# Layer one's decode attention moved between the tiles of the first projection, with keys turned by VectorE

## What was changed

Stage 4 disappears. Its work stands in stage 2, in another form:

- The blocks of the projection are taken kind by kind: all queries (tiles 0 to 23), all keys (24 to 47), all values (48 to 71).
- Six key units (half the batch, one group: 4 x 0.5 MB) are loaded by GpSimd in pieces of 256 columns, 16 DMAs of 128 KB each, so that VectorE's 32x32 transposes (24 of 128x1024, after the tiles in `KT_AT`) leave the keys with 32 of a head's 64 numbers on the partitions. The queries are spread into a zeroed matrix `qx` and are the stationary operand (128x32), the keys move (128 columns): 32 matmuls per unit, after the tiles in `KD_AT`. Logits are 128 rows (4 sequences x 32) wide, keys along the free dimension, so that one softmax needs only VectorE and ScalarE.
- Six value units (4 DMAs of 0.5 MB) are loaded next; the turned probabilities are the stationary operand (128x32), the values move (512 columns): 8 matmuls per unit, after the tiles in `VD_AT`.
- Smaller pieces: the bias of the old keys (L665), the new keys' logits (L677), turning of the probabilities (L683), their spreading for the new values (L689), turning of the result (L697), and VectorE's parts of the same, some of it among the steps of the prompt attention.
- The stores of the new decode rows go out ahead of the prompt's, and ScalarE waits for the first alone; keys have three row buffers. GpSimd's masks don't wait for the stores any more.
- Unchanged: one cache copy behind each weight block on SP's queue. The loads of layer two's cache keep their places.

```diff
+        KD_AT = (24, 25, 35, 38, 45, 48)
+        VD_AT = (55, 56, 60, 62, 66, 69)
@@ SP, w_block
+                if k == B_AIN:
+                    j = j // 4 % 3 * 12 + j // 12 * 4 + j % 4
@@ GpSimd
+            def load_kd(u):
+                if u == 1:
+                    pool.wait_ge(S["biasd_done"], 1)
+                if u >= 2:
+                    pool.wait_ge(S["kd_used"], u - 1)
+                st, g = u // 3, u % 3
+                for j in range(4):
+                    src = t[f"cache_a_win{g}"][0, 4 * st + j].rearrange("(k r) a h d -> k r a (h d)", r=DIL[g][1])[:, 0, 0, :]
+                    for a in range(4):
+                        pool.dma_start(land8[32 * a:32 * a + 32, 4 * (u % 2) + j].rearrange("p (k n) -> p k n", k=4),
+                                       src[:, 256 * a:256 * a + 256].rearrange("(k p) n -> p k n", k=4)).then_inc(d_landed[u % 2], 16)
+            def load_vd(y):
+                if y < 2:
+                    pool.wait_ge(S["kd_used"], 5 + y)
+                else:
+                    pool.wait_ge(S["pvd_done"], y - 1)
+                st, g = y // 3, y % 3
+                for j in range(4):
+                    src = t[f"cache_a_win{g}"][0, 4 * st + j].rearrange("(k r) a h d -> k r a (h d)", r=DIL[g][1])[:, 0, 1, :]
+                    pool.dma_start(land8[:, 4 * (y % 2) + j], src).then_inc(d_landed[y % 2], 16)
-            pool.wait_ge(S["bias_evac"], 10)
-            pool.wait_ge(S["rows_stored"], 16 * 12)
+            pool.wait_ge(S["bias_evac"], 9)
+            pool.wait_ge(S["pnd_ready"], 1)
+            pool.wait_ge(S["pd_turned"], 2)
             for h in range(H):
+                if h == 1:
+                    pool.wait_ge(S["pvd_done"], 5)
...
-            for i in range(2, 2 * NB):
-                load(i)
@@ TensorE
+            def scores_d(x):
+                st, k = x // 3, x % 3
+                if x == 0:
+                    pe.wait_ge(S["qx_ready"], 1)
+                    pe.wait_ge(S["biasd_read"], 1)
+                pe.wait_ge(S["kd_turned"], 4 * (x + 1))
+                if x >= 2:
+                    pe.wait_ge(S["logd_read"], x - 1)
+                for hd in range(8):
+                    for j in range(4):
+                        o = ((k * 4 + j) * 8 + hd) * H
+                        mm = pe.matmul(bk[4 + x % 2][32 * j:32 * j + 32, 0:P], qx_f[:, st, o:o + 32], kd[:, 4 * (x % 2) + j, :, hd, :],
+                                       start=(hd == 0), stop=(hd == 7))
+                mm.then_inc(S["kd_used"], 1)
+            def values_d(y):
+                st, k = y // 3, y % 3
+                pe.wait_ge(d_landed[y % 2], unit_landed(6 + y))
+                pe.wait_ge(S["ptd_ready"], st + 1)
+                ...
+                for x in range(2):
+                    for j in range(4):
+                        mm = pe.matmul(bk[6 + x][32 * j:32 * j + 32, :], PTd[:, st, k, 32 * j:32 * j + 32], land8[:, 4 * (y % 2) + j, 512 * x:512 * x + 512],
+                                       start=(k == 0), stop=(k == NG - 1))
+                mm.then_inc(S["pvd_done"], 1)
@@ TensorE, in the loop over the tiles i of the projection
+                    if i in KD_AT:
+                        scores_d(KD_AT.index(i))
+                    if i in VD_AT:
+                        values_d(VD_AT.index(i))
@@ VectorE
+            KT_AT = (12, 13, 14, 15, 16, 17, 18, 19, 31, 32, 33, 34, 35, 36, 37, 37, 42, 43, 44, 44, 45, 46, 47, 47)
             for i in range(72):
-                g, kind, c = i // 24, i // 8 % 3, i % 8
+                kind, g, c = i // 24, i // 8 % 3, i % 8
...
+                if i in KT_AT:
+                    for n in range(24):
+                        if KT_AT[n] == i:
+                            dve.wait_ge(d_landed[n // 4 % 2], unit_landed(n // 4))
+                            dve.transpose(land8[:, n % 8, :], land8[:, n % 8, :]).then_inc(S["kd_turned"], 1)
@@ VectorE, before the prompt attention
-            dve.wait_ge(S["rows_stored"], 16 * 12)
@@ ScalarE
-                    act.wait_ge(S["rows_stored"], 32 * (r // 8))
+                    act.wait_ge(S["rown_stored"], 16 * (r // 8))
...
-                    act.dma_start(out, src[:, RT - n_t:RT, :]).then_inc(S["rows_stored"], 16)
-                    act.dma_start(t[f"a_win{g}_sample"][0, :, DIL[g][0] - 1, kv].rearrange("b h d -> b (h d)"), rown).then_inc(S["rows_stored"], 16)
+                    act.dma_start(t[f"a_win{g}_sample"][0, :, DIL[g][0] - 1, kv].rearrange("b h d -> b (h d)"), rown).then_inc(S["rown_stored"], 16)
+                    act.dma_start(out, src[:, RT - n_t:RT, :]).then_inc(k_stored[g] if kv == 0 else S["rows_stored"], 16)
+            act.wait_ge(S["rown_stored"], 16 * 6)
@@ TensorE and VectorE: the whole of stage 4 (turn, squares, softmax, L688 to L726; L1213 to L1254) is taken out; what is left of it is
+            dve.wait_ge(S["pt_ready"], 2 * H)
+            dve.wait_ge(S["rown_stored"], 16 * 6)
             for e in range(2):
+                dve.tensor_copy(oT[64 * e:64 * e + 64, :, SEQ:R], pv1[64 * e:64 * e + 64].rearrange("p b c -> p c b")).then_inc(S["oa_ready"], 1)
```

More of the change, by code:

```diff
@@ L51 @@
 W1_DMAS = 16 * 25
[L54 to L55 removed]
+NLA = 388
+NLQ = NLA // 4
 NS = 2
@@ L143, in program @@
         p_landed = [ctx.enter_context(nc.semaphore(f"p_landed{i}")) for i in range(NC)]
+        k_stored = [ctx.enter_context(nc.semaphore(f"k_stored{i}")) for i in range(NG)]
+        d_landed = [ctx.enter_context(nc.semaphore(f"d_landed{i}")) for i in range(2)]
         g_landed = [ctx.enter_context(nc.semaphore(f"g_landed{i}")) for i in range(4)]
@@ L526, in _ @@
                                         rc2[:, 3 * (u % 4):3 * (u % 4) + 3].unsqueeze(2).broadcast_to([P, 3, P]), ALU.mult).then_inc(S["bdiag_ready"], 1)
-            for i in range(2 * NB + 2, len(items)):
+            for i in range(2, len(items)):
                 load(i)
@@ L564, in _ @@
                 mm.then_inc(S["bias_done"], 1)
-            for s in range(NSL4):
-                mm = pe.matmul(bk[5][:, 4 * s * H:4 * (s + 1) * H], oh[:, 1022 + s * P:1022 + (s + 1) * P], table, start=True, stop=True)
-            mm.then_inc(S["bias_done"], 1)
             for rt in range(RT):
@@ new lines, in _ @@
+                    if i in KD_AT:
+                        scores_d(KD_AT.index(i))
+                    if i == 49:
+                        pe.wait_ge(S["qkx_ready"], 1)
+                        pe.wait_ge(S["logd_read"], 5)
+                        for st in range(2):
+                            for k in range(NG):
+                                for j in range(4):
+                                    o = (k * NB + 4 * st + j) * H
+                                    mm = pe.matmul(bk[4][32 * j:32 * j + 32, NG * st + k:NG * st + k + 1], qkx_f[:, o:o + 32], ones[:, 0:1], start=True, stop=True)
+                        mm.then_inc(S["newlog_done"], 1)
@@ new lines, in _ @@
+                    if i == 52:
+                        for st in range(2):
+                            pe.wait_ge(S["pd_ready"], st + 1)
+                            for k in range(NG):
+                                mm = pe.transpose(bk[4 + st][:, k * P:(k + 1) * P], LAd[:, st, k * P:(k + 1) * P], ident[:, :])
+                            mm.then_inc(S["pd_turned"], 1)
+                    if i == 57:
+                        pe.wait_ge(S["pnd_ready"], 1)
+                        for st in range(2):
+                            for k in range(NG):
+                                mm = pe.matmul(bk[4 + st][:, k * P:(k + 1) * P], ones[:, :], pnd[:, NG * st + k, :], start=True, stop=True)
+                        mm.then_inc(S["pnd_done"], 1)
```

390 lines of the change are left out of this document (190 added, 200 removed).

## The computation

```python
DIL_PATTERNS = ((128, 1), (512, 4), (2048, 16))      # window, dilation of the three groups

def dilated_group(q, k, v, q_idx, window, dil, table):
    offs = dil * jnp.arange(window // dil + 1)         # 129 keys: 128 old ones and the new one
    ...
    logits = jnp.einsum('bqhd,bqjhd->bqhj', q, kg) * ATTN_SCALE + bias
    o = jnp.einsum('bqhj,bqjhd->bqhd', (e / s), vg)
    return o, m + jnp.log(s)                           # the three groups are merged by their denominators

def mixer_a_sample(h, bufs, w_in, w_out, table):
    qkv = (h @ w_in).reshape(bsz, nt, N_DIL, 3, N_HEADS, HEAD_DIM)
    for g, (window, dil) in enumerate(DIL_PATTERNS):
        kv_all = jnp.concatenate([bufs[g], qkv[:, :, g, 1:3]], axis=1)
        o, l = dilated_group(qkv[:, :, g, 0], kv_all[:, :, 0], kv_all[:, :, 1], q_idx, window, dil, table)
        new_bufs.append(kv_all[:, kv_all.shape[1] - keep:])
    return merge_by_denominator(outs, lses).reshape(bsz, nt, ATTN_WIDTH) @ w_out, new_bufs
```

## Baseline

| | us |
|---|---|
| three runs: median (lowest to highest) | 1943.52 (1934.84 to 1977.62) |
| the profiled execution | 1929.27 |
| its span, first to last instruction | 1927.6 |
| TensorE busy, share of the span | 1710.1, 89% |
| VectorE, ScalarE, GpSimd busy | 568.7, 226.9, 317.7 |
| mean granted TensorE clock | 0.88 of full |

### Profiler output for the unedited kernel

How to read it: one execution, slowest core, us unless ns; L and a number is a source line. 1 busy time by engine, 2 the same in 40 slices (tenths; PEclk the granted TensorE clock), 3 DMA queues, 4 the chain that set the end, 5 groups by cost and what they waited for, 6 DMA issues and landing times.

```text
span 1927.6 us, 23264 instructions
## 1 busy us (share of the span) xinstructions
PE 1710.1 (89%) x8890; PEld 1436.9 (75%) x8890; DVE 568.7 (30%) x1449; ACT 226.9 (12%) x687; POOL 317.7 (16%) x379
## 2 busy tenths in 40 slices
PE   5999999699998994999999997999987645899996
PEld 4878787588898984888888886877754423688885
DVE  3111111255212012455544443513444500322002
ACT  0010001244111000000000000114522200000000
POOL 0000000124110101323233331002213342000000
PEclk8799999799655566899999999998998877899998
DMA  5599999900233528789988896891015664575440
GB/s 170 206 377 391 391 393 387 355 1 1 73 101 96 164 102 249 247 326 339 342 327 322 332 349 234 273 391 56 1 58 179 203 207 147 214 282 182 145 152 23
DMA packets 180926, 423.43 MB, mean 220 GB/s; under 512 B 13208, under 2 KB 154824, under 8 KB 178008
## 3 DMA queue, kind: packets, MB, share of 16 engines
q1 hardware_dynamic: 147992, 327.49, 46.1%
q0 software_dynamic: 25712, 84.25, 13.7%
q10 hardware_dynamic: 7120, 10.32, 1.7%
HBM read 413.88 MB, written 192.48 MB: 315 GB/s over the span
## 4 chain that ended last, share of the span: by engine, by line
PE 80%; DVE 6%; issue 4%; DMA 4%; POOLq 2%; ACT 1%; ACTq 1%; POOL 1%; SPq 0%; DVEq 0%
PE bank L587 21%; PE bank L744 6%; PE bank L757 6%; PE bank L828 6%; PE bank L722 4%; PE bank L701 4%; PE bank L848 4%; PE bank L675 4%; PE bank L775 3%; PE bank L782 3%; PE bank L778 3%; DMA a_win_sample<-oT 3%; PE bank L905 2%; PE bank L630 2%; POOLq L369 1%
## 5 line engine op out<-in xcount | busy, mean ns | idle before, releaser
L587 PE MATMUL bank<-hT,wring 128*128 128x264 f32 x1664 | 393.0, 393 | 1.1 <-DMA wring<-a_w_in 0.8
L587 PEld LDWEIGHTS bank<-hT,wring 128*128 128x128 f32 x1664 | 319.1, 194 | 56.2 <-DMA wring<-a_w_in 1.3
L517 POOL DMA_INDIRECT cring<-cache_b_kv,keyrow x128 | 128.5, 1004 | 246.0 <-PE bank L782 215.6
L675 PE MATMUL bank<-ident,cring 128*128 128x128 f32 x512 | 103.1, 353 | 27.6 <-DVE bias L345 14.6
L744 PE MATMUL bank<-hT,wring 128*128 128x264 f32 x512 | 116.9, 393 | 8.2 <-DVE hT L1096 8.2
L828 PE MATMUL bank<-area,wring 128*128 128x264 f32 x512 | 119.2, 386 | 0.4 <-issue 0.4
L744 PEld LDWEIGHTS bank<-hT,wring 128*128 128x128 f32 x512 | 99.1, 194 | 26.0 <-issue 8.6
L757 PE MATMUL bank<-area,wring 128*128 128x264 f32 x512 | 114.2, 386 | 1.4 <-DVE area L1274 1.4
L675 PEld LDWEIGHTS bank<-ident,cring 128*128 128x128 f32 x512 | 82.5, 196 | 43.5 <-issue 21.4
L757 PEld LDWEIGHTS bank<-area,wring 128*128 128x128 f32 x512 | 97.2, 190 | 18.4 <-DVE area L1272 1.8
L828 PEld LDWEIGHTS bank<-area,wring 128*128 128x128 f32 x512 | 97.2, 190 | 16.9 <-issue 0.8
(11 more groups left out here) (276 smaller groups left out, 2119.5 us busy)
## 6 DMA issues: line engine op xcount, KB each, us to landing
a_win_sample<-cache_a_win SPq DMA_DIRECT2D x64, 2047.0 KB, 17.6
wring<-a_w_in SPq DMA_DIRECT2D x36, 1024.0 KB, 16.5
wring<-mlp_w_up SPq DMA_DIRECT2D x32, 1024.0 KB, 5.4
wring<-mlp_w_down SPq DMA_DIRECT2D x32, 1024.0 KB, 5.1
a_win_sample<-cache_a_win SPq DMA_DIRECT2D x16, 2044.0 KB, 13.4
cring<-cache_a_win POOLq DMA_DIRECT2D x48, 512.0 KB, 5.7
cring<-cache_b_kv POOLq DMA_DIRECT2D x128, 128.0 KB, 3.1
cring<-cache_b_kv SPq DMA_DIRECT2D x128, 128.0 KB, 3.0
```

What stands on the lines that cost most here:

```text
L517: pool.indirect_dma_start(out=land[:, s4, u * 512:(u + 1) * 512], out_offset=None, in_=rows, in_offset=bass.IndirectOffsetOnAxis(ap=keyrow ...
L587: mm = pe.matmul(bk[half][0:width, 0:R], wring[:, blk % NW, c, half * P:half * P + width], rhs[:, c, :], start=(c == 0), stop=(c == DC - 1))
L675: mm = pe.transpose(bk[2 + n % 2][:, i * P:(i + 1) * P], src[i], ident[:, :])
```

## Forecast, written ahead of the run

The first projection was taken to be bound by TensorE and full DMA engines at once. 1929.27 - 213 + 62 - 4 + 1 + 1.5 = 1777 us, plus half of 14 us, gave 1784 us, range 1746 to 1826.

## Timing with the edit

The kernel now needs 6.4% less time.

The changed kernel takes **1812.99 us** (median of 3 runs, 1812.0 to 1819.59) against 1943.52: a ratio of 0.936 (95% interval 0.929 to 0.943). The prediction said 1784 with a range of 1746 to 1826. A second set of six runs on another chip gave 1814.76 us against 1959.42 us, 0.931 (0.922 to 0.941). Ratios and their intervals are taken over the runs within 1.5% of the fastest of the same kernel, medians and ranges over all.

What follows compares the result with a forecast made beforehand.

Steps and rivals of the forecast that it cites:

- rival 2: First projection: waits for key or value units stop the tiles, so +62 and +38 both count: 1822 us, chance 0.19.
- the forecast net 213: Stage 4, 213.9 us, leaves the path in full, less 1 us for copying decode columns into `oT`.
- The transfers: First projection: net 21.5 MB more on DMA engines without free time, 55 to 66 us, taken as 62.
- Rival 1: First projection: transfers are hidden and TensorE bounds it, +28 instead of +62 us: 1750 us, chance 0.17.
- TensorE's additions: First projection: scores 15, values 18, small matmuls 5, together 38 us (33 to 55), hidden under late weights.
- The 26 us to spare: First projection: TensorE needs about 310 us, the transfers 336, so TensorE's additions cost nothing.
- the place to watch: First projection: VectorE waiting for a late key unit would delay copies that free banks 0 and 1 for TensorE.
- The stores: ScalarE's store waits, 40.3 us, go without gain; at the projection's end the small store first gains 4 us (0 to 12).
- The term "1.5 us": Start of the program: 0.5 MB more under way costs 1.5 us.
- the stages behind keep their lengths: Sign that the forecast is right: stages after the output projection take as long as before.
- Rivals 3 and 4: First projection: cold-clock tiles after short stalls, 1970 us, chance 0.04; or key pieces starved of DMA, above 2000 us, chance 0.04.
- Rival 3: First projection: short stalls before most blocks cool TensorE's clock; all 72 tiles cold gives 1970 us, chance 0.04.

Runs made afterwards that it cites:

- the doubled products: Every score and value matmul of the decode attention issued twice, no byte more, against the changed kernel: 1806.69 us, ratio 0.931.
- filler: Thirty-two unread matrix products at the start of layer two's prompt attention, added to the kernel with twelve copies moved and first key unit held back: 1744.62 us.

## Review

### Why the prediction was right, and where it was off

**The number.** 1812.99 us lies in the range of 1746 to 1826, but 29 us above the forecast and outside the forecast's own range of 1762 to 1805. The place where it lies was in the range for rival 2 (both additions pay), whose mechanism did not come. That it fell inside is in part luck.

**What bounds the kernel, and what goes.** Right. Stage 4, in which TensorE was busy for 202.8 of 213.9 us at a granted clock of 0.51 with a DMA share of 0.32, went with 212.3 us of the forecast net 213.

**The transfers.** Right in kind: share 1.00, SP's issues long from the second unit on, TensorE waiting for `wring`. The size was 69.4 us against 62, inside the bounds. By the DMA records the time of all 16 engines spent on cached keys and values in the projection rose from 5.2 to 68.3 us, by 63.1. The rate that the sum needed was 389 GB/s or 325 by a share; what the stretch moved was 373 to 380. SP's full queue agrees with the DMA records of before: issuing a block took 0.37 us with 1024 to 1306 packets of SP's queue not yet landed (74 to 103 us), and 3.4 to 5.2 us with 1587 to 1734 of them (183 to 241 us). Rival 1 (hidden) would have had 310 us or less for the stage with few waits for weights; the 39.1 us of waits, the copies that gave 40 us and the units not loaded that gave 52 refute it. Its own number, +28 for a projection that TensorE bounds, measured 17: the additions were smaller than 38 us, and so were the stalls that go, of which the prediction took 20 us although has 9.7 us without TensorE busy (274 less 264.3) and the waits for ScalarE were 8.9.

**TensorE's additions.** Hidden, as forecast, and rival 2 (both pay) falls with the doubled products: 21 us more of work, 4 to 6 us more of time. The terms were too large: scores 11.7 for 15 and values 11.5 for 18 us, as 384 records take 30 ns each and 96 take 120, where the neighbours' rows had been scaled to 38 and 188. The 26 us to spare were a slip of the sum: TensorE's 310 us hold for the whole projection (291 us before), the transfers' 336 for 274 of them. Over the whole the transfers' figure would be 353, and 43 to spare; measured are 360.5 against 308, 52.

**VectorE.** No wait for a landed unit, so the place to watch stayed quiet. One wait of 2.7 us was for VectorE's 32 copies for `qx` (the prediction said 2).

**The stores.** Half right. ScalarE still waited for its small stores, five times for 6 to 10 us where it had been three times for 12 to 15, but TensorE no longer stood behind it. At the projection's end the first exponential came 8.8 us after the last copy instead of 12.8 (and -6.1 us for the stretch, -4 forecast):

```profile
432.16 0.29 ACTq L1676 DMA_DIRECT2D a_win_sample<-oT  x1
...
432.48 0.40 ACTq L1677 DMA_DIRECT2D a_win_prompt<-area  x1
440.96 0.61 ACT L1704 ACTIVATE turned<-turned,small 128x384 f32<-128x384 f32 x1 [8.84 <-DMA a_win_sample<-oT]
```

**The start.** The term "1.5 us" was mis-sized: 6.1 us. The prediction counted 0.5 MB on the engines, but not who was waiting for what lay behind. Holding the unit back showed that the whole first key unit cost 12 us of start.

**The clock behind the change.** This is the step that failed: "the stages behind keep their lengths". Layer two's prompt attention took 20.1 us more in the profile and its decode 7.6; with 4.2 by which the first prompt attention exceeded its forecast +1 that is 32 of the 43 us between the profiled execution and the forecast 1777. The rest is the projection (7) and the start (5), less 2 for the stores, and small ones. The runs show in its place that the prompt attention's length is not set by the instructions alone: it goes with how long the granted clock stays at 0.50 (18.5 to 107 us) after a pause of 1.8 us that every kernel without filler has, and before and the changed kernel's variants both drew 112.6 and 118.9 us. Layer one's prompt attention is alike: 113.6 and 118.9 us before, 113.2 to 118.9 with the change. Whether the decode's extra 2 to 10 us (219.9 to 225.4 in eleven profiles with the change, 215.3 and 217.4 before) is a draw as well stays open. Adding half of the 14 us between profile and median was in the right direction, and too small: on three chips before measured 1959 to 1963 us, not 1943.5.

**Rivals 3 and 4.** The granted clock was 0.94 over the projection. Rival 3's mechanism was at work in small: the granted clock fell to 0.50 at six of the nine waits, those of 4.9 us and more, but only for 6.8 us each. A key unit's pieces landed 9.2 us after their issue (median). That a landing is in part a fixed delay agrees with the trace of before, where a load of 0.5 KB took 5.3 us. Neither rival decided anything.

### What to carry to other kernels

Moving work that TensorE bounds at a granted clock of 0.51 into a stage with full DMA engines (share 1.00) was worth 213 us minus the bytes; ask what else of that stage can leave it, since copies that nobody waits for gave back 38 to 53 us. Give a load that is needed late a wait of its own, so that it doesn't stand ahead of constants at the start, which cost 12 us here. Where a stage begins with a pause and then stays at a granted clock of 0.50, here for 18.5 to 107 us, compare several executions before its length is put down to an edit.

### What the runs showed that was not expected

- **The clock comes back on its own time.** At the same pause of 1.8 us in front of the first turning of layer two, in each of eleven profiles without a filler, the granted clock fell to 0.50, and the stage then had 18.5, 32.6, 63, about 101 or 107 us at that level, though TensorE was recorded busy (107.9 of 108 us). Once back at 1.00 it stayed there until the next stage. How late it came back was drawn each time.
- **A megabyte has no one price.** Twelve copies out of the projection took 21.8 MB of copies with them and gave 38 to 41 us, 1.8 us for a megabyte, where 21.5 MB more of keys and values had cost 69 us, 3.2 us for a megabyte. By the DMA records of the changed kernel's projection a megabyte took 2.40 us of all 16 engines as a copy within HBM (packets of 65504 bytes), 2.91 as a cached key or value (4096 bytes) and 3.06 as a weight block (1024 bytes). With fewer copies the same full engines moved less: 355 GB/s at a share of 0.99. The rest is that TensorE's own 308 us are near. Whether it is the size of the packets or where they go that sets the price no run shows.
- **Two small sets of loads set waits of TensorE**: the constants at the start (22.0 to 11.4 us) and the compression weights (23.8 to 40.6 us when copies run beside them).
